# Hyena convolution: transforms over 256 samples taken as two of half the length

**Profile.** How to read it: one execution, slowest core, us unless ns; L and a number is a source line. 1 busy time by engine, 2 the same in 40 slices (tenths; PEclk the granted TensorE clock), 3 DMA queues, 4 the chain that set the end, 5 groups by cost and what they waited for, 6 DMA issues and landing times. The chain is left out here.

```text
span 3322.9 us, 46909 instructions
## 1 busy us (share of the span) xinstructions
PE 3030.7 (91%) x16892; PEld 2548.1 (77%) x16892; DVE 2060.5 (62%) x3054; ACT 1541.7 (46%) x2269; POOL 0.2 (0%) x4
## 2 busy tenths in 40 slices
PE   8999999889998998799999979888789986999998
PEld 7687766667777777688888748866578885999997
DVE  2555755566555841487887666745475555888885
ACT  2323244433444221466666443334344444677764
POOL 0000000000000000000000000000000000000000
PEclk8999999999999988999999989999989997999999
DMA  5111511042212424599999403521062243999994
GB/s 204 57 70 75 187 58 38 26 164 108 76 64 91 171 88 177 220 402 407 404 404 408 186 38 127 196 99 57 26 253 89 77 161 158 403 423 422 423 422 171
DMA packets 77188, 634.04 MB, mean 191 GB/s; under 512 B 9806, under 2 KB 11792, under 8 KB 13328
## 3 DMA queue, kind: packets, MB, share of 16 engines
q1 hardware_dynamic: 77072, 632.51, 48.2%
HBM read 631.43 MB, written 1.05 MB: 190 GB/s over the span
## 5 line engine op out<-in xcount | busy, mean ns | idle before, releaser
L191 PE MATMUL ps<-rounded,rounded 128*128 128x256 f32 (+1 forms) x1856 | 639.4, 345 | 66.1 <-DVE rounded L182 36.8
L2604 DVE TENSOR_TENSOR rounded<-high_arena,rounded 128x1024 fp32r<-128x1024 f32 x512 | 592.3, 1218 | 166.2 <-ACT rounded L2548 166.2
L192 PE MATMUL ps<-rounded,rounded 128*128 128x256 f32 (+1 forms) x1856 | 628.6, 339 | 0.0
L193 PE MATMUL ps<-rounded,rounded 128*128 128x256 f32 (+1 forms) x1856 | 628.1, 338 | 0.0
L167 PEld LDWEIGHTS ps<-low_arena,high_arena 128*128 128x128 f32 x4672 | 535.9, 193 | 26.1 <-issue 13.8
L167 PE MATMUL ps<-low_arena,high_arena 128*128 128x128 f32 x4672 | 537.4, 276 | 19.3 <-DMA high_arena<-in_e_w 11.6
L182 DVE TENSOR_TENSOR rounded<-low_arena,rounded 128x1024 fp32r<-128x1024 f32 (+3 forms) x344 | 368.6, 1096 | 252.4 <-ACT rounded L178 248.2
L2548 ACT ACTIVATE rounded<-high_arena 128x1024 fp32r<-128x1024 f32 x512 | 498.9, 1050 | 18.1 <-PE ps L2508 14.5
L2507 PE MATMUL ps<-rounded,rounded 128*128 128x512 f32 x1024 | 421.4, 411 | 27.5 <-DVE rounded L2604 27.5
L191 PEld LDWEIGHTS ps<-rounded,rounded 128*128 128x128 f32 x1856 | 360.6, 194 | 110.8 <-DVE rounded L182 35.6
L2508 PE MATMUL ps<-rounded,rounded 128*128 128x512 f32 x1024 | 405.5, 396 | 0.0
(11 more groups left out here) (320 smaller groups left out, 3147.0 us busy)
## 6 DMA issues: line engine op xcount, KB each, us to landing
high_arena<-in_e_w SPq DMA_DIRECT2D x248, 1024.0 KB, 8.0
high_arena<-in_e_w SPq DMA_DIRECT2D x77, 2048.0 KB, 9.7
low_arena<-in_d_wm SPq DMA_DIRECT2D x48, 1024.0 KB, 4.9
high_arena<-in_d_modlater SPq DMA_DIRECT2D x40, 1024.0 KB, 4.9
low_arena<-in_d_wml SPq DMA_DIRECT2D x32, 1024.0 KB, 4.9
low_arena<-in_d_wh SPq DMA_DIRECT2D x16, 1536.0 KB, 6.8
low_arena<-in_d_wa SPq DMA_DIRECT2D x16, 1536.0 KB, 6.9
low_arena<-in_d_wo SPq DMA_DIRECT2D x8, 1024.0 KB, 4.8
```

The lines of the kernel that those rows point to most:

```text
L191: pe.matmul(out, l_hi, r_hi, start=(k == 0), stop=False)
L192: pe.matmul(out, l_lo, r_hi, start=False, stop=False)
L193: last = pe.matmul(out, l_hi, r_lo, start=False, stop=(k == n - 1))
L2604: v.tensor_tensor(w_lo[i % NB], pair_of(i), w_hi[i % NB].bitcast(F32), ALU.subtract).then_inc(w_split, 1)
```

**Old kernel.**

| what | us |
|---|---|
| time, median of 3 runs | 3327.45 (3326.64 to 3327.61) |
| span of the profiled execution | 3322.9 |
| busy in that span: TensorE / VectorE / ScalarE | 3030.7 / 2060.5 / 1541.7 |
| first layer: spectra, then the next stage's first matmul | from 93.56; 110.54 |
| second layer: spectra, then the next stage's first matmul | from 1975.68; 1993.66 |
| Hyena stage of the first layer, 110 to 316: TensorE / VectorE / ScalarE busy | 201.56 / 109.93 / 51.89 |
| Hyena stage of the second layer, 1993 to 2120: TensorE / VectorE / ScalarE busy | 113.11 / 82.41 / 47.91 |

**Reference program.**

```python
def _hyena_filters(L, w1, b1, w2, b2, w3, freq, delta):
    ...
    hdn = jnp.sin(freq * (hdn @ w2 + b2))
    h = ((hdn @ w3) * jnp.exp(-t * jnp.abs(delta))).astype(jnp.float32)
    h = h.reshape(L, 2, H_WIDTH)
    h = h * lax.rsqrt(jnp.sum(h * h, axis=(0, 1), keepdims=True) + EPS)
    return h[:, 0], h[:, 1]

def _bidir_longconv(u, hf, hb):
    L = u.shape[1]
    n = 2 * L
    taps = jnp.concatenate([hf, jnp.zeros_like(hf[:1]), jnp.flip(hb[1:], axis=0)], axis=0)
    U = jnp.fft.rfft(u.astype(jnp.float32), n=n, axis=1)
    Hf = jnp.fft.rfft(taps, n=n, axis=0)
    return jnp.fft.irfft(U * Hf[None], n=n, axis=1)[:, :L]

def _hyena_seq(hx0, hx1, hv, conv_w, conv_b, filt, bias):
    u = _short_conv(jnp.concatenate([hx0, hx1, hv], axis=-1), conv_w, conv_b)
    x0, x1, v = jnp.split(u.astype(jnp.float32), 3, axis=-1)
    hf, hb = _hyena_filters(u.shape[1], *filt)
    z = v * x1
    z = _bidir_longconv(z, hf, hb) + bias.astype(jnp.float32) * z
    return (x0 * z).astype(hx0.dtype)
```

**Modification.** The 256 samples are dealt into even and odd ones, and the table holds eight 128x128 blocks (cosine and sine, even and odd, forth and back). The forward transform gives the even and the odd part, each 128 frequencies; ScalarE copies the even part out of PSUM, and VectorE forms the difference and the sum, which are the two halves of the frequencies. After the multiplication by the spectrum VectorE forms sums and differences again, for even and odd samples, and the inverse transform gives each parity by itself. The filters' spectra are formed likewise. `z` is written dealt by parity, and the gated output is written back in order. `wave(r)` and `out_wave(r)` are the cosine (r = 0) or sine part over both halves of the frequencies.

```diff
@@ stage_norm_filter, TensorE
-            for tt in range(2):
+            by_parity = hid_all.rearrange("p (t i) -> p i t", i=2)
+            for i in range(2):
...
             for q in range(8):
...
-                last = accumulate(pe, K.ps[:, bank, :], lambda t: K.dft[:, cs, t, ft * P:ft * P + P],
-                                  lambda t: sums[:, t, cs * D + half * 512:cs * D + half * 512 + 512], 2)
-                last.then_inc(spectra_done, 1)
+                cs, i, half = q // 4, q // 2 % 2, q % 2
+                pe.matmul(K.ps[:, q, :], K.dft[:, 2 * cs + i, :], sums[:, i, cs * D + half * 512:cs * D + half * 512 + 512],
+                          start=True, stop=True).then_inc(spectra_done, 1)
@@ stage_norm_filter, VectorE
             for j in range(2):
+                odd = K.ps[:, 4 * j + 2:4 * j + 4, :]
+                both = [K.spec[:, j, i, :].rearrange("p (b n) -> p b n", b=2) for i in range(2)]
+                v.wait_ge(copied, j + 1)
+                v.wait_ge(spectra_done, 4 * j + 4)
+                v.tensor_tensor(both[1], both[0], odd, ALU.subtract).then_inc(folded, 1)
+                v.wait_ge(folded, 2 * j + 1)
+                v.tensor_tensor(both[0], both[0], odd, ALU.add).then_inc(folded, 1)
                 v.wait_ge(following.rounded, j + 1)
                 remainder(v, first_granule(j)[1], granule(j), first_granule(j)[0]).then_inc(following.split, 1)
+            v.wait_ge(folded, 4)
@@ stage_norm_filter, ScalarE
-            for q in range(8):
-                cs, ft, half = q // 4, q // 2 % 2, q % 2
-                bank = (0, 1, 2, 3, 4, 5, 7, 6)[q]
-                act.wait_ge(spectra_done, q + 1)
-                act.activation(K.spec[:, cs, ft, half * 512:half * 512 + 512], K.ps[:, bank, :], ACT.Copy).then_inc(copied, 1)
-                if q in (1, 3):
-                    act.wait_ge(rn_step, 5)
-                    K.early.wait(act, 0)
-                    round_off(act, first_granule(q // 2)[0], granule(q // 2)).then_inc(following.rounded, 1)
+            act.wait_ge(rn_step, 5)
+            K.early.wait(act, 0)
+            for j in range(2):
+                act.wait_ge(spectra_done, 4 * j + 2)
+                act.activation(K.spec[:, j, 0, :].rearrange("p (b n) -> p b n", b=2), K.ps[:, 4 * j:4 * j + 2, :], ACT.Copy).then_inc(copied, 1)
+                round_off(act, first_granule(j)[0], granule(j)).then_inc(following.rounded, 1)
@@ stage_hyena, TensorE: analyse
-                for cs, out in enumerate((zr, zi)):
-                    for ft in range(2):
-                        last = accumulate(pe, out[:, ft], lambda t: K.dft[:, cs, t, ft * P:ft * P + P],
-                                          lambda t: ztok[:, t], 2)
+                for i in range(2):
+                    for r in range(2):
+                        last = pe.matmul(parity(i)[:, r, :], K.dft[:, 2 * r + i, :], ztok[:, i].rearrange("p s c -> p (s c)"),
+                                         start=True, stop=True)
@@ stage_hyena, TensorE: synthesise
-                for q in range(ns):
-                    last = accumulate(pe, back[:, q * SEQ:q * SEQ + SEQ],
-                                      lambda f: (yr if f < 2 else yi)[:, f % 2, q, :],
-                                      lambda f: K.dft[:, 2 + f // 2, f % 2, :], 4)
+                for q in range(2 * ns):
+                    s, i = q // 2, q % 2
+                    last = accumulate(pe, back[:, q * P:q * P + P], lambda r: gathered[:, i, r, s, :],
+                                      lambda r: K.dft[:, 4 + 2 * r + i, :], 2)
@@ stage_hyena, ScalarE (last in each step, after the weights)
+            def open_(u):
+                act.wait_ge(analysed, u + 1)
+                act.activation(spread[:, 0], parity(0), ACT.Copy).then_inc(opened, 1)
@@ stage_hyena, VectorE: the product z
-                    v.tensor_tensor(z[s], x1, vv, ALU.mult).then_inc(z_ready, 1)
+                    v.tensor_tensor(by_parity(z[s]), in_order(x1), in_order(vv), ALU.mult).then_inc(z_ready, 1)
@@ stage_hyena, VectorE: mix
-                ch.then(v.tensor_tensor(yr, zr, hr, ALU.mult))
-                ch.then(v.tensor_tensor(tmp, zi, hi, ALU.mult))
-                ch.then(v.tensor_tensor(yi, zi, hr, ALU.mult))
-                ch.then(v.tensor_tensor(tmp2, zr, hi, ALU.mult))
+                v.wait_ge(opened, u + 1)
+                ch.then(v.tensor_tensor(spread[:, 1], spread[:, 0], parity(1), ALU.subtract))
                 ch.wait()
-                v.tensor_tensor(yr, yr, tmp, ALU.subtract).then_inc(mixed, 1)
-                v.tensor_tensor(yi, yi, tmp2, ALU.add).then_inc(mixed, 1)
+                ch.then(v.tensor_tensor(spread[:, 0], spread[:, 0], parity(1), ALU.add))
+                ch.wait()
+                ch.then(v.tensor_tensor(out_wave(0), wave(0), hr, ALU.mult))
+                ch.then(v.tensor_tensor(cross(0), wave(1), hi, ALU.mult))
+                ch.then(v.tensor_tensor(out_wave(1), wave(1), hr, ALU.mult))
+                ch.then(v.tensor_tensor(cross(1), wave(0), hi, ALU.mult))
+                ch.wait()
+                ch.then(v.tensor_tensor(mixed_waves[:, 0], mixed_waves[:, 0], crossed[:, 0], ALU.subtract))
+                ch.then(v.tensor_tensor(mixed_waves[:, 1], mixed_waves[:, 1], crossed[:, 1], ALU.add))
+                ch.wait()
+                for i, op in enumerate((ALU.add, ALU.subtract)):
+                    v.tensor_tensor(gathered[:, i].rearrange("p j s c -> p j (s c)"), mixed_waves[:, :, 0, :], mixed_waves[:, :, 1, :],
+                                    op).then_inc(mixed, 1)
@@ stage_hyena, VectorE: output
-                v.tensor_tensor(K.YB[:, bass.ds(u, 1), t0:].rearrange("p a t -> p (a t)"), yc, x0[s],
+                v.tensor_tensor(in_order(K.YB[:, bass.ds(u, 1), t0:].rearrange("p a t -> p (a t)")), by_parity(yc), in_order(x0[s]),
                                 ALU.mult).then_inc(unit_out, 1)
```

More of the change, by code:

```diff
@@ L356, in stage_norm_filter @@
     names = ("consts_in", "late_consts_in", "ones_set", "tanh_done", "silu_done", "modulated", "mod_step", "layer_done", "sin_in", "sin_done", "decay_done", "taps_made", "taps_summed", "rn_step",
-             "spectra_done", "copied", "chain", "acts", "hidden", "padded", "x_squared", "x_summed", "rooted",
+             "spectra_done", "copied", "folded", "chain", "acts", "hidden", "padded", "x_squared", "x_summed", "rooted",
              "scaled", "h_done", "h_rounded", "h_split")
     with stage(nc, *names) as (consts_in, late_consts_in, ones_set, tanh_done, silu_done, modulated, mod_step, layer_done, sin_in, sin_done, decay_done, taps_made, taps_summed, rn_step,
-                               spectra_done, copied, chain, acts, hidden, padded, x_squared, x_summed, rooted,
+                               spectra_done, copied, folded, chain, acts, hidden, padded, x_squared, x_summed, rooted,
                                scaled, h_done, h_rounded, h_split), nc.Block() as block:
@@ L442, in _ @@
             pe.wait_ge(padded, 2)
-            for tt in range(2):
+            by_parity = hid_all.rearrange("p (t i) -> p i t", i=2)
+            for i in range(2):
                 for n in range(4):
-                    q = 4 * tt + n
+                    q = 4 * i + n
                     if q >= 4:
                         pe.wait_ge(taps_made, q - 3)
-                    t, c = slice(tt * P, tt * P + P), slice(n * 512, n * 512 + 512)
-                    pe.matmul(K.ps[:, 2 + q % 4, :], hid_all[:, t], w3_all[:, c], start=True, stop=True).then_inc(hidden, 1)
+                    c = slice(n * 512, n * 512 + 512)
+                    pe.matmul(K.ps[:, 2 + q % 4, :], by_parity[:, i, :], w3_all[:, c], start=True, stop=True).then_inc(hidden, 1)
             if first:
@@ L605, in _ @@
             round_off(act, K.Hhi[:, KC - 1, :], raw[:, KC - 1, :]).then_inc(h_rounded, 1)
-            for q in range(8):
-                cs, ft, half = q // 4, q // 2 % 2, q % 2
-                bank = (0, 1, 2, 3, 4, 5, 7, 6)[q]
-                act.wait_ge(spectra_done, q + 1)
-                act.activation(K.spec[:, cs, ft, half * 512:half * 512 + 512], K.ps[:, bank, :], ACT.Copy).then_inc(copied, 1)
-                if q in (1, 3):
-                    act.wait_ge(rn_step, 5)
-                    K.early.wait(act, 0)
-                    round_off(act, first_granule(q // 2)[0], granule(q // 2)).then_inc(following.rounded, 1)
-            act.wait_ge(copied, 8)
+            act.wait_ge(rn_step, 5)
[4 more added lines that the diff above has]
+                round_off(act, first_granule(j)[0], granule(j)).then_inc(following.rounded, 1)
             act.wait_ge(h_rounded, KC)
@@ L623, in stage_hyena @@
     names = ("tile_in0", "tile_in1", "tile_used", "projected", "centred", "convolved", "z_ready", "z_turned",
-             "z_copied", "analysed", "mixed", "synthesised", "descaled", "unit_out", "chain", "w_rounded", "w_split")
```

(28 more changed lines are left out.)

**Forecast.** The prediction took a loop between TensorE and VectorE to bound the kernel around the change. Loop growth of 12 us less 8 from the spectra gave +4, so 3331 us, range 3321 to 3342.

**Effect.** Run time went up by 0.78%.

The changed kernel takes 3353.59 us (median of 4 runs, 3349.14 to 3355.03) against 3327.53 before: 1.0078 times as long, 95% interval 1.0064 to 1.0093. It is slower by about 26 us. The profiled execution has a span of 3352.9 us, 30.0 more than that of before.

The account below looks back on a forecast made before the run.

Parts of the forecast that it names:

- VectorE's chain grows by about 2.75 us in the first layer and 1.7 in the second: Between a unit's transforms: four more VectorE steps (difference, sum, two gathers), three waiting for the step before; 2.75 and 1.7 us.
- The inverse transform falls from 3.61 to about 1.9 us, and from 1.99 to 1.0: TensorE's inverse transform per unit: halved matmul columns cut it to about 1.9 us in the first layer, 1.0 in the second.
- A unit's loop grows by about 1.1 and 0.7 us: TensorE-VectorE loop per unit: growth over six periods and first unit 9.4 and 5.8 us; after last units' give-back, +6.8 and +5.1.
- The halved forward transform only lengthens the wait: Forward transform on TensorE: shrinks as much as the inverse, but runs beside the wait for VectorE, so only lengthens that wait.
- The spectra give back about 8 us: Filters' spectra: 16 matmuls become 8, VectorE passes follow; next stage starts about 4.4 us earlier in one layer, 3.3 in the other.
- Strongest way to a clearly slower time: accesses of VectorE with stride two cost twice: Product z and gated output: 1.2 and 0.7 us more a unit on the loop, about 3346 us; slower overall had chance 0.32.

**Why the prediction was right in its sum and wrong in its time.**

The forecast was 3331 us, between 3321 and 3342, most likely no measurable change; 3353.6 was measured, slower by 0.78%. The main cause of the measured outcome is TensorE's clock. Between the forward and the inverse transform of a unit stands VectorE's chain of multiplies and sums. The four VectorE steps that the change adds to it make TensorE wait about 4 us before every inverse transform inside the steps. Behind each such wait of the first layer its granted clock is 0.50 instead of 1.00, and the halved inverse transform took 3.77 us where 1.9 were expected; in the second layer four of six were slowed. With unread matmuls put into that wait the clock stayed at 1.00 there, the transform took 2.05 us, and the kernel 3329.6 us: the clock is worth 21 to 24 of the 26 us. With the four VectorE steps alone put into the kernel before, and no product shortened, it took 3370.9 us, 45 more, so the loss doesn't need the narrow products.

The steps of the prediction, each with what was measured:

- *VectorE's chain grows by about 2.75 us in the first layer and 1.7 in the second.* Right: it grew from 3.8 to 6.7 us and from 2.2 to 4.05. ScalarE's new copy did not hold it up: it ended at 197.97 us in the unit whose chain began at 200.10, when VectorE was free.
- *The inverse transform falls from 3.61 to about 1.9 us, and from 1.99 to 1.0.* This is the step that failed. It priced TensorE's work behind a wait at the durations of a TensorE that had hardly idled, and put the clock at nothing. The measured 3.77 us, and the 1.84 to 2.08 us of four units of the second layer, were at the lower clock for most or all of their time, and the projection behind the first took 6.16 us instead of 5.3. At the higher clock, with the unread matmuls, the transforms took 2.05 and 1.16 us.
- *A unit's loop grows by about 1.1 and 0.7 us.* Near with the clock held (0.9 and 1.0 with the unread matmuls), wrong in the changed kernel itself: 3.6 and 2.4.
- *The halved forward transform only lengthens the wait.* Right: with the chain's end fixed by VectorE, it came out as idle time. Where the inverse transform was put behind another projection, which gave TensorE work to do meanwhile, the kernel took 3304.15 us; there the savings on TensorE did count.
- *The spectra give back about 8 us.* Right: from their first matmul to the Hyena stage it took 3.8 us less in each layer, 7.6 in all (3.3 and 4.4 were expected).
- *Strongest way to a clearly slower time: accesses of VectorE with stride two cost twice.* They cost nothing: the product `z`, read with stride two, took 693 ns on average against 692, and the gated output, read and written so, 693 and 694 in its two groups against 691 and 693. The time of that rival, 3346 us, was near the measured one, for another reason.

The sum of these steps was +4 us; with the clock held by the unread matmuls the kernel came out 3.5 us above the one before. So near a hit is in part luck. In that run the two Hyena stages grew by 7.5 and 9.3 us where 6.8 and 5.1 were expected, and the 5 us too little were made up for by time outside them and by the spread of the runs (the slowdown's interval, 0.02 to 0.26%, is 0.7 to 8.6 us).

The trace before had the warning in it. Each layer's spectra began after an idle time of 5.91 us, and in the second layer their first 3.82 us ran at a clock of 0.50 (the column before the last two):

```profile
1975.68:1979.50 3.82, 3.82 (x5) 1.76 (x6) 3.82 (x7) 1.47 (x3) 0.00 (x0) 0.50 0.00 0
```

The wait that the prediction's own steps add up to, 1.36 + 1.7 + 1.0 = 4.1 us in the second layer, lies between this one and the 1.36 us of the kernel before, which its TensorE took at a clock of 1.00.

The Trainium skill's page "TensorE: Matmul & The Clock Gate", section "HAM oscillation — how this bites in real kernels", tells of a kernel whose TensorE waited in every tile of a loop and began each tile at the lower clock, and it puts the transition's price down once per tile. The traces here agree for the first layer, about 3.77 us at a clock of 0.50 behind each of six waits of 3.63 to 4.20 us, and not for every wait of the second. There the waits were for DMA; here they are for VectorE.

**What to carry to other kernels.**

Halving a product on one engine by adding steps on another gained nothing here while the added steps lay on the loop between the two, not even with the clock held (3329.6 us). So first look for which engine the other waits, and give it other work there before shortening it: here the inverse transform put behind one more projection, with the same added steps, gave 3304.15 us, 49 less than the change as made. When a forecast contains a new wait of TensorE of some microseconds, price the work behind it at both levels of the clock, and look in the trace for what followed waits of that size.

**What was not expected of the hardware.**

The length of the wait alone did not decide the clock. In the kernel with only the VectorE steps added, a wait of 2.37 us was followed once by a transform at a mean clock of 0.68 (5.41 us) and once, two units later, by one at 1.00 (3.72 us). In the changed kernel's second layer a wait of 3.94 us was followed by a transform at a mean clock of 0.91, the fall coming at its end and in the projection behind it (4.15 us instead of 2.71), and two units later the same wait by one at 0.50; the first wait of that layer, 3.45 us, was followed by a transform and a projection at 1.00. Nor were shorter waits safe: before the last inverse transform of the first layer, where no unread matmuls were put, a wait of 2.12 us was followed by a mean clock of 0.54 in the kernel with unread matmuls elsewhere, and in the changed kernel one of 2.00 us by 1.00. What decides it these runs do not show. So a unit that the profile shows undisturbed is no proof that the next one will be.
